# Latent attention: rotary key, root and table moved between the products, a head's products spread over its slot

### Which function is being tuned?

```python
def mixer_ab(x, cos_a, sin_a, cos_b, sin_b, w_in, q_norm, w_q_up, kv_norm, w_kv_up, w_out):
    h = x @ w_in
    ...
    out_a = dilated_mixture(qa, ka, va).astype(x.dtype)
    cq = rms_norm(h[..., o3:o4], q_norm, RMS_EPS)
    qb = (cq @ w_q_up).reshape(B, S, B_HEADS, B_NOPE + B_ROPE)
    q_pe = apply_rope(qb[..., B_NOPE:], cos_b, sin_b, B_ROPE)
    qb = jnp.concatenate([qb[..., :B_NOPE], q_pe], axis=-1)
    ckv = rms_norm(h[..., o4:o5], kv_norm, RMS_EPS)
    kv = (ckv @ w_kv_up).reshape(B, S, B_HEADS, B_NOPE + B_V)
    k_pe = apply_rope(h[..., o5:].reshape(B, S, 1, B_ROPE), cos_b, sin_b, B_ROPE)
    kb = jnp.concatenate([kv[..., :B_NOPE], jnp.broadcast_to(k_pe, (B, S, B_HEADS, B_ROPE))], axis=-1)
    vb = kv[..., B_NOPE:]
    out_b = dense_attention(qb, kb, vb, (B_NOPE + B_ROPE) ** -0.5).astype(x.dtype)
    return jnp.concatenate([out_a, out_b], axis=-1) @ w_out
```

### What was edited?

The rotary key's tile is projected first of the latents. Its rotation, the root for the query latent and the root table are put among the latent projections. In the first latent slot the splits of the query latent come first. The nominal number of steps of a latent head's products falls from 11 to 7 (first slot: 15 to 9), so that the weave lays them across the slot. Units 6 and 7 of the mixture do their value products a slot after their turns. The rounding of weights goes back to ScalarE five gate tiles later.

```diff
--- before.py
+++ after.py
@@ -602,9 +602,9 @@
     gate_a(4)
     scan(KT - 1)
     split_hr(KT - 1)
-    p.add("round_by", arg="act")
     for n in (6, 1, 3, 5, 7):
         gate_a(n)
+    p.add("round_by", arg="act")
     p.outputs([("w_rnn_proj", "w_rnn_proj", n) for n in range(KT)], "hr", ALL_K, h, merge,
               lambda n: (("merged", n),), together=0)
     norm_tile, norm_square, norm_finish = rms_norm("mlp", h, lambda k: ("x", "mix", k), (("tile", "w_up", 31),),
@@ -688,7 +688,7 @@
     run(project_p(0, 0, KT))
     p.flush()
     p.add("load_mask", before=p.take(("xr", 0)))
-    embed(0, "ple", h, "ab", a, (("tile", "ab_latent", 5),), True)
+    embed(0, "ple", h, "ab", a, (("tile", "ab_latent", QL + KVL - 1),), True)
     p.add("logs")
 
 
@@ -794,39 +794,50 @@
         sq = mom.square(m[i], (("latent", i),), ("lat_sq", [m[6]]))
         p.add("gain_latent", i, n=i, buf=m[i], before=(("latent", i), sq), arg=at)
 
+    kpe = QL + KVL
+
     def latents():
-        for i in range(QL + KVL + 1):
+
+        def root():
+            q_mom.root(p.bank(0, 2, ("rstd", "q_lat")), 1.0 / Q_LORA, RMS_EPS, frees=(("q_up_in", 7),), over=B_DIM, step=m[6])
+
+        for i in (kpe, *range(kpe)):
             got = p.bank(0, 2, ("latent", i))
             yield from p.products([("ab_latent", "ab_latent", i, got)], "ab", ALL_K, a)
             p.add("latent", i, n=i, bank=got[0], buf=m[i], before=p.take(m[i]))
             p.free[m[i]] = (("hi", "lat", i), ("lo", "lat", i))
             if i < QL:
                 gain_latent(q_mom, i, ("q_norm", i))
+            if i == 0:
+                p.later(2, lambda: p.add("rotate_kpe", buf=m[kpe], tmp=m[6], before=(("latent", kpe),),
+                                         before_tmp=p.take(m[6], ("kpe_rot",))))
+            if i == QL - 1:
+                p.later(2, root)
+            if i == QL:
+                p.later(2, lambda: p.add("root_table", before=(("rstd", "q_lat"), ("kpe_rot",))))
             yield
 
     lat_free = lambda i: (("tile", "ab_q_up", 7),) if i < QL else (("tile", "ab_kv_up", 7),)
 
+    def split_latent(i):
+        p.split("lat", i, a[i], m[i], (("gain_latent", i),), lat_free(i), lo="pool" if i % 2 else "dve")
+
     def first_latent():
 
 
-        kpe = QL + KVL
-        for i in range(QL, QL + KVL):
+        for i in range(QL):
+            split_latent(i)
+        yield
+        for i in range(QL, kpe):
             gain_latent(kv_mom, i, ("kv_norm", i - QL))
-        for i in range(QL):
-            p.split("lat", i, a[i], m[i], (("gain_latent", i),), lat_free(i), lo="pool" if i % 2 else "dve")
         yield
-        q_mom.root(p.bank(0, 2, ("rstd", "q_lat")), 1.0 / Q_LORA, RMS_EPS, frees=(("q_up_in", 7),), over=B_DIM, step=m[6])
-        yield
-        p.add("rotate_kpe", buf=m[kpe], tmp=m[6], before=(("latent", kpe),), before_tmp=p.take(m[6], ("kpe_rot",)))
-        for i in range(QL, QL + KVL):
-            p.split("lat", i, a[i], m[i], (("gain_latent", i),), lat_free(i), lo="pool" if i % 2 else "dve")
-        p.split("lat", kpe, a[kpe], m[kpe], (("kpe_rot",),), (("kpe_copied", 1, 1),), lo="dve", rows=slice(B_NOPE, B_DIM))
-        p.free[m[kpe]] = (("hi", "lat", kpe), ("lo", "lat", kpe))
-        yield
-        p.add("root_table", before=(("rstd", "q_lat"), ("kpe_rot",)))
+        for i in range(QL, kpe):
+            split_latent(i)
         head = qkv_latent(0)
         yield from some_of(head, QL)
         kv_mom.root(p.bank(0, 2, ("rstd", "kv_lat")), 1.0 / KV_LORA, RMS_EPS, frees=(("kv_up_in", 7),), step=m[6])
+        p.split("lat", kpe, a[kpe], m[kpe], (("kpe_rot",),), (("kpe_copied", 1, 1),), lo="dve", rows=slice(B_NOPE, B_DIM))
+        p.free[m[kpe]] = (("hi", "lat", kpe), ("lo", "lat", kpe))
         yield from head
 
     def qkv_latent(hh):
@@ -876,9 +887,9 @@
             p.add("logs")
             part, steps = latents(), latent_steps
         elif slot < n_a + 1 + B_HEADS:
-            part, steps = qkv_latent(slot - n_a - 1), 2 * head_steps + 1
+            part, steps = qkv_latent(slot - n_a - 1), head_steps + 2
             if slot == n_a + 1:
-                part, steps = first_latent(), 2 * head_steps + 5
+                part, steps = first_latent(), head_steps + 4
         elif slot == n_a + 1 + B_HEADS:
             p.flush()
             load_p(1, m[0:2])
@@ -893,11 +904,11 @@
             part, steps = some_of(steps_2, (KT - 3) * ahead_2), (KT - 3) * ahead_2
         soft, turns, vals = slot - 2, slot - 3, slot - 4
         softmax = None if not 0 <= soft < n_ab else mixture_softmax(soft) if soft < n_a else latent_softmax(soft - n_a)
-        if 0 <= turns < n_a:
+        if 0 <= turns < n_a - 2:
             values = chained(mixture_turns(turns), mixture_values(turns))
         else:
-            values = in_turn(mixture_values(vals) if n_a <= vals < n_ab else None, mixture_turns(turns) if 0 <= turns < n_ab else None)
-        weave((part, steps), (softmax, 4), (values, 8, 0.3 if turns == 0 else 0.12 if turns < n_a else 0.05))
+            values = in_turn(mixture_values(vals) if n_a - 2 <= vals < n_ab else None, mixture_turns(turns) if 0 <= turns < n_ab else None)
+        weave((part, steps), (softmax, 4), (values, 8, 0.3 if turns in (0, n_a - 2) else 0.12 if turns < n_a else 0.05))
 
         def values_of(i):
             return (("pv", i, 3),)
```

### What does the profiler show before the change?

How to read it: one execution, slowest core, us unless ns; L and a number is a source line. 1 busy time by engine, 2 the same in 40 slices (tenths; PEclk the granted TensorE clock), 3 DMA queues, 4 the chain that set the end, 5 groups by cost and what they waited for, 6 DMA issues and landing times.

```text
span 2465.7 us, 27233 instructions
## 1 busy us (share of the span) xinstructions
PE 2350.7 (95%) x10316; PEld 1854.8 (75%) x10316; DVE 1327.5 (54%) x2108; ACT 1049.3 (43%) x1684; POOL 605.5 (25%) x336
## 2 busy tenths in 40 slices
PE   6899998999999999997889999999999999999999
PEld 4567886878888887675677888887666677888887
DVE  5667376244444434557747545446477746444455
ACT  4444277333323344445445423235455545323234
POOL 3332355640000055332222000004544440000022
PEclk9899999999999999998999999999999999999999
DMA  4111222333233332111012333332211112333232
GB/s 147 35 37 52 84 86 77 111 103 103 94 90 111 95 102 77 43 57 33 18 54 77 103 94 107 94 102 78 85 52 59 57 57 86 102 94 99 90 102 69
DMA packets 56721, 198.29 MB, mean 80 GB/s; under 512 B 6416, under 2 KB 6928, under 8 KB 56592
## 3 DMA queue, kind: packets, MB, share of 16 engines
q1 hardware_dynamic: 55296, 194.28, 25.3%
q10 hardware_dynamic: 1296, 2.27, 0.3%
HBM read 194.43 MB, written 2.10 MB: 80 GB/s over the span
## 4 chain that ended last, share of the span: by engine, by line
PE 72%; DVE 15%; ACT 7%; issue 3%; POOL 2%; ACTq 0%; DVEq 0%; POOLq 0%
PE bank L1259 23%; PE bank L1261 23%; PE bank L1260 23%; DVE stats_sb L1788 2%; PE bank L1265 1%; DVE pt_lo L1609 1%; DVE t_tiles L1797 1%; ACT w_hi L1404 1%; ACT pt_hi L1429 1%; ACT t_tiles L1454 1%; POOL w_lo L1923 1%; POOL m_tiles L1959 1%; DVE w_hi L1588 1%; DVE t_tiles L1668 1%; ACT qk_hi L1429 1%
## 5 line engine op out<-in xcount | busy, mean ns | idle before, releaser
L1259 PE MATMUL bank<-a_hi,w_hi 128*128 128x512 f32 x1512 | 615.3, 407 | 33.9 <-POOL a_lo L1946 13.9
L1260 PE MATMUL bank<-a_lo,w_hi 128*128 128x512 f32 x1512 | 595.3, 394 | 0.0
L1261 PE MATMUL bank<-a_hi,w_lo 128*128 128x512 f32 x1512 | 594.5, 393 | 0.0
L1259 PE MATMUL bank<-h_hi,w_hi 128*128 128x512 f32 x1296 | 516.1, 398 | 6.9 <-DVE h_lo L1853 3.5
L1261 PE MATMUL bank<-h_hi,w_lo 128*128 128x512 f32 x1296 | 505.1, 390 | 0.0
L1260 PE MATMUL bank<-h_lo,w_hi 128*128 128x512 f32 x1296 | 505.0, 390 | 0.0
L1923 POOL TENSOR_TENSOR w_lo<-w_raw,w_hi 128x1024 fp32r<-128x1024 f32 x157 | 376.9, 2404 | 496.0 <-ACT w_hi L1404 446.4
L1404 ACT ACTIVATE w_hi<-w_raw 128x1024 fp32r<-128x1024 f32 x335 | 351.4, 1051 | 314.6 <-PE bank L1261 303.1
L1578 DVE TENSOR_TENSOR w_lo<-w_raw,w_hi 128x1024 fp32r<-128x1024 f32 x202 | 251.2, 1245 | 235.1 <-ACT w_hi L1404 233.2
L1259 PEld LDWEIGHTS bank<-a_hi,w_hi 128*128 128x128 f32 x1512 | 287.5, 190 | 110.2 <-issue 43.3
L1261 PEld LDWEIGHTS bank<-a_hi,w_lo 128*128 128x128 f32 x1512 | 287.5, 190 | 61.6
(11 more groups left out here) (293 smaller groups left out, 2678.6 us busy)
## 6 DMA issues: line engine op xcount, KB each, us to landing
w_raw<-in_weights SPq DMA_DIRECT2D x359, 512.0 KB, 3.5
x_resid<-in_x ACTq DMA_DIRECT2D x8, 256.0 KB, 9.2
out<-x_resid SPq DMA_DIRECT2D x8, 256.0 KB, 2.0
m_tiles<-in_p SPq DMA_DIRECT2D x6, 256.0 KB, 3.7
mats<-in_mats SPq DMA_DIRECT2D x1, 320.0 KB, 8.1
cos_sb<-in_rope SPq DMA_DIRECT2D x1, 256.0 KB, 8.8
sin_sb<-in_rope SPq DMA_DIRECT2D x1, 256.0 KB, 9.6
t_tiles<-in_positions SPq DMA_DIRECT2D x1, 256.0 KB, 3.8
```

The source lines that it names most:

```text
L1259: pe.matmul(out, w_parts[0], x_parts[0], start=start, stop=False)
L1260: pe.matmul(out, w_parts[0], x_parts[1], start=False, stop=False)
L1261: return pe.matmul(out, w_parts[1], x_parts[0], start=False, stop=stop)
```

### How long did it take before?

| what | value |
|---|---|
| median of 3 runs | 2463.88 us |
| the profiled execution, its own time | 2467.0 us |
| its span in the trace | 2465.7 us |
| TensorE (PE) busy | 2350.7 us, 95% |
| VectorE (DVE) busy | 1327.5 us, 54% |
| ScalarE (ACT) busy | 1049.3 us, 43% |
| GpSimd (POOL) busy | 605.5 us, 25% |
| mean granted TensorE clock | 0.987 |

### What did the forecast say?

VectorE's serial work was taken to set the length of the stretch after the latent projections. Gains of 6 + 5 + 1 less 2 us made 10 us: 2464 - 10 = 2454 us, 8 times in 10 between 2446 and 2462.

### What happened to the run time?

The kernel now needs 0.61% more time.

The changed kernel takes 2479.94 us, the median of 4 runs (2478.48 to 2482.92), against 2464.51 us for the kernel before in the same comparison: a ratio of 1.0061, 95% interval 1.0045 to 1.0076. It is slower by 15 us; 10 us less had been forecast.

What follows compares the result with a forecast made beforehand.

Steps and rivals of the forecast that it cites:

- Serial VectorE work moved under the latent projections: Between latent projections and first head: rotary key, root and root table run earlier, removing 6 of 11.6 us idle time.
- Products between the turns: In the latent heads: products laid across the slot cover a third of 16 us of TensorE waits, 5 us gained.
- against it stand 2 us of new waits: Loss set against the gains, with no place named: new waits cost 2 us in all.
- The strongest way to the other side: Latent heads: late query and key delay next slot's scores about 2 us in eight slots, near 2470 us; slower 0.08.
- Clock, counted as 1 us of gain: TensorE's clock, given as 0.88 in the latent heads, may give 1 us back.
- Later rounding of gate weights by VectorE: VectorE's later rounding of gate weights lies under a full TensorE and costs nothing.

Runs made afterwards that it cites:

- the chain alone: Changed kernel with spread and moved values undone, leaving early rotary key, root and table, first latent slot's order and later rounding: 2461.45 us, 0.9972 of the kernel before.

### Why was the prediction wrong?

**Main cause.** The kernel became 15 us slower because the spread lays a latent head's two products across the whole slot (7 nominal steps where there were 11), so that query and key of that head are evacuated and split too late for its scores at the beginning of the next slot. Behind the key-value evacuation the trace shows 0.69 us on VectorE, the high parts on ScalarE, and two low parts of 1.25 us each on GpSimd, 4.00 us in all; the scores start 0.15 us after the last one. TensorE's waits for these low parts rose from 3.3 to 20.2 us, in seven heads of eight. With the spread put back alone they were gone and the kernel took 2463.67 us instead of 2479.94 us (0.9991 of the kernel before); with the spread as the only edit the kernel before took 2478.06 us (1.0051). With the spread kept but one of the two low parts taken out of that tail, by splitting the query ahead of the key-value product, the waits fell to 11.0 us and the kernel was level with the kernel before (0.9999), although TensorE's order was that of the changed kernel.

**Serial VectorE work moved under the latent projections, counted as 6 us of idle time gone: right alone, not in the whole change.** With spread and moved values put back, the ratio was 0.9972, about 7 us, of which the profiled execution shows 3.6 us in the stage; TensorE's idle time between the last latent's evacuation and the first head's scores fell from 11.6 to 6.3 us. In the changed kernel it stayed at 11.9 us, though VectorE's work over 32 us from the last latent's evacuation fell from 27.25 to 18.42 us; from the first latent's evacuation to those scores it took 58.1 us where the kernel before took 59.2. The first head's scores waited 4.9 us for their low part there, and turned low parts cost 5.9 us. So VectorE's load did not by itself set the length of this stretch, as I had read from its share. I also wrote that TensorE is nearly never idle elsewhere; of its 115 us of idle time before (2465.7 less 2350.7), 48 lie in the first 500 us (451.70 busy), which does not touch the sum.

**Products between the turns cover a third of 16 us of waits, counted as 5 us: right in what it covers, wrong as the whole account of the spread.** The waits that it was counted from fell from 16.1 to 8.2 us, a half. Over the stage, waits for the turned low parts and for the low part in front of a value product fell from 22.2 to 14.1 us; with the spread alone put back they were 21.2 us. **The step that failed is the next one, "against it stand 2 us of new waits": there were 16.9 us of them (20.2 less 3.3), all for late queries and keys.**

**The strongest way to the other side, late query and key, 2 us in each of eight slots: right in its mechanism and nearly in its size, wrong in its chance.** It named eight waits of 2 us and a time of 2470 us; there were seven, 2.9 us each on average (20.2 / 7). Slower got a chance of 0.08. The trace of the kernel before could have told: there the last low part ended only 0.15 us ahead of the head's scores in two heads and 1.05 to 1.32 us ahead in three (3.33 to 5.16 us in the other three), with about 16 us from one head's scores to the next (110.4 us for seven). The key-value evacuation began 7.6 to 10.1 us behind the preceding head's first scores; the spread moved it to 11.1 to 13.5 us behind them. A delay of some 3 us against a slack of about 1 us or less makes a wait in most heads. I set a guess of 2 us where this slack had to be read off.

**Dose.** With 11, 9 and 7 nominal steps for a head's products, all else as changed, the ratios to the kernel before are 0.9991, 0.9963 and 1.0061. Half of the spread takes the cover and has 5.0 us of waits for late splits; the last two steps add 15.2 us of them.

**Moved value products, no term of their own: open.** With spread in place, putting them back gave 1.0043 instead of 1.0061; without the spread, 0.9972 instead of 0.9991. Both say a cost of 0.2%, some 4 to 5 us, but intervals overlap in both. In the first pair 2.3 us of it are in the way to the first head's scores (55.8 instead of 58.1 us), where TensorE's idle time falls from 11.9 to 7.3 us; in the second pair this way (55.7 and 55.8 us) and the stage (230.0 and 230.3 us) are equally long. A cost beside the spread is likely, one without it is not shown.

**Clock, counted as 1 us of gain: wrong.** Over the span the mean granted clock fell from 0.987 to 0.983. Executions of the kernel before differ among themselves in step with it, from 2462.0 us at 0.988 to 2474.5 us at 0.981. At 0.983 it took 2470.3 and 2470.4 us, the changed kernel 2478.5 and 2482.9 us; at 0.981, 2474.5 us against 2479.8 and 2480.1 us. So, as an estimate from these few executions, 5 to 13 us of the loss are there at equal clock. What is left of the 15 us goes with the lower clock, and whether the waits bring that about is not shown. A part of the fall is outside the stage, in an order of work that the change does not touch. The stretch with the second layer's attention, 1700 to 2100 us, first before, then after:

```profile
1700.00:2100.00 400.00, 379.76 (x1712) 283.44 (x1711) 253.15 (x412) 212.70 (x379) 155.81 (x87) 1.00 0.22 68
```

```profile
1700.00:2100.00 400.00, 377.90 (x1679) 280.02 (x1679) 257.50 (x415) 210.65 (x378) 158.32 (x88) 0.98 0.21 64
```

(Moved by the 11.2 us of the delay, 1711.2 to 2111.2 us, the kernel after has 0.98 as well.) A clock lower by 0.02 over 400 us costs up to some 8 us, an estimate from these rounded figures, and the instructions behind this stretch are 4.7 us later than those ahead of it (15.9 less 11.2). The Trainium skill, "TensorE: Matmul & The Clock Gate", part 1, "What's actually happening", has only two clocks, 1.2 and 2.4 GHz, with the lower one following idle time; the clocks of 0.79 and 0.89 in the stretches of the stage, where TensorE has waits of up to 4.93 us, agree with that as means of the two. It doesn't explain why the same instructions ran at a mean of 1.00 once and 0.98 once. In the profiled executions it went with the full spread: all four kernels that have it show 0.98 in this stretch and take 1051.4 to 1052.1 us from the layer norm to the last activation, the other four 0.99 or 1.00 and 1046.8 to 1050.0 us. One of the four is the kernel with the query split earlier, which is as fast as the kernel before. What set this was not tried.

**Later rounding of gate weights by VectorE, counted as nothing: not contradicted.** It was in every run but the spread alone, and the run with the chain alone, which has it, gained. By itself it was not run.

The Trainium skill, "TensorE: Matmul & The Clock Gate", "Step-by-step: what each phase is for", says that matmuls stay in program order. The trace agrees: while the scores waited 3.15 us, no later matmul overtook them. So the place of a dependent product in the plan is a promise of when its inputs are ready.

### What carries over to other kernels?

When other products are spread as filler over a stage to cover its waits, read the slack of what the filler itself produces off the old trace: how long before the next stage's first use its last output is ready (here 0.15 to 1.32 us in five heads of eight), against how far the move delays it (here about 3 us). Such a move pays until that slack is used up and then costs per stage, so try a step between (here 9 instead of 7 or 11, the best of the three at 0.9963). Or shorten the tail first, by giving the next engine each part as soon as it is there.

### What was not expected of the hardware?

GpSimd's low part takes as long on 64 or 96 partitions as on 128: 1.26 us at the median for the 18 of query and key in the stage (16 of them on 64 or 96 partitions), 1.29 us for 14 on 128 partitions in the second layer's attention. Two short tiles in a tail cost as much as two full ones.

Three of the moved VectorE operations on 32 partitions were stretched: 2.82 us for the rotary key's first product after the change, where the next two of the same shape took 0.68 us; before it 1.78 and 2.72 us. In all three cases a GpSimd operation had begun just ahead of them. VectorE and GpSimd of the kernel after, in order of time:

```profile
1094.81 2.40 POOL L1934 TENSOR_TENSOR w_lo<-w_raw,w_hi 128x1024 fp32r<-128x1024 f32 x1 [0.19 <-ACT w_hi L1415]
1094.93 2.82 DVE L1820 TENSOR_TENSOR m_tiles<-m_tiles,sin_sb 32x512 f32<-32x512 f32 x1
```

And of the kernel before:

```profile
1127.58 1.26 POOL L1946 TENSOR_TENSOR a_lo<-m_tiles,a_hi 128x512 fp32r<-128x512 f32 x1 [4.72 <-DVE m_tiles L1811]
1127.60 1.78 DVE L1813 TENSOR_TENSOR m_tiles<-m_tiles 32x512 f32<-32x512 f32 x1
...
1131.89 2.58 POOL L1923 TENSOR_TENSOR w_lo<-w_raw,w_hi 128x1024 fp32r<-128x1024 f32 x1 [3.05 <-ACT w_hi L1404]
1132.30 2.72 DVE L1817 TENSOR_TENSOR rstd_sb<-rstd_sb,sin_sb 32x512 f32<-32x512 f32 x1
```

Each ends about 0.54 us after GpSimd's (1097.75 and 1097.21, 1129.38 and 1128.84, 1135.02 and 1134.47), as if its work had begun only then. The Trainium skill, "SBUF — State Buffer", "SBUF: two separate sides", says that a VectorE operation with two inputs in SBUF and a GpSimd operation that reads SBUF exclude each other for a whole instruction, whichever begins first. These three agree, and so does the rest of both traces: each has 50 of VectorE's two-input operations on 512 columns from SBUF that began with more than 0.05 us of a GpSimd operation still to run, and all 50 ended 0.54 to 0.62 us after it. So a part of what the earlier chain brought may be that the table's last operation no longer waits (2.72 us before, 0.69 us after), and that the wait now falls on the rotary key's first product, among the latent projections; by itself that was not run.
